# Four-tap convolution of three gate jobs: from TensorE to ScalarE and VectorE, with the step's VectorE work laid out over other rows

**Trace summary.** The page is one execution under the profiler, slowest core; times in us unless marked ns, Lnnn a source line. Parts: engine busy times, 40 slices in busy tenths (PEclk is TensorE's granted clock), DMA queues, the critical chain, the costliest instruction groups (busy, mean ns, idle before and its releaser), DMA issues.

```text
span 918.8 us, 13719 instructions; the slowest of 8 cores (910.0 to 918.8 us)
## 1 busy us (share of the span) xinstructions
PE 823.8 (90%) x4580; PEld 448.3 (49%) x4580; DVE 478.6 (52%) x764; ACT 431.2 (47%) x670; POOL 63.0 (7%) x67
## 2 busy tenths in 40 slices
PE   1872999899978898889999999999999999999994
PEld 0430455445544664445555555554555545555552
DVE  6478457677549476555225741267422684225223
ACT  2595445775766857653146431474314743143100
POOL 0000000000001001020001200012000120001000
PEclk9976899999999999999999999999999999999998
DMA  8898259989966789999446964469744597455242
GB/s 244 172 245 148 53 94 224 140 129 146 160 174 95 148 115 264 287 205 294 141 141 184 263 233 140 149 185 255 235 147 153 164 217 265 148 173 168 89 147 76
DMA packets 64418, 161.03 MB, mean 175 GB/s; under 512 B 15968, under 2 KB 49248, under 8 KB 52064
## 3 DMA queue, kind: packets, MB, share of 16 engines
q1 hardware_dynamic: 56688, 137.66, 52.1%
q0 software_dynamic: 7664, 22.51, 18.3%
HBM read 161.00 MB, written 34.25 MB: 213 GB/s over the span
## 4 chain that ended last, share of the span: by engine, by line
PE 70%; DMA 11%; DVE 8%; ACT 5%; issue 4%; SPq 1%; DVEq 0%; ACTq 0%
PE ps L658 23%; PE ps L639 19%; PE ps L415 11%; PE ps L537 5%; DMA wup_b<-r 3%; PE ps L393 3%; DVE ti L1151 3%; PE ps L433 2%; DMA r<-wup_b 2%; PE ps L452 2%; DMA yc_spill<-xall 2%; DMA r<-w_in_a 2%; PE ps L472 2%; DMA gg_spill<-r 1%; PE ps L482 1%
## 5 line engine op out<-in xcount | busy, mean ns | idle before, releaser
L639 PE MATMUL ps<-hn,r 128*128 128x428 bf16 (+1 forms) x1280 | 237.0, 345 | 5.0 <-ACT hn L866 2.9
L658 PE MATMUL ps<-r 128*128 128x428 bf16 (+1 forms) x1280 | 233.3, 341 | 5.9 <-DVE r L1467 5.9
L639 PEld LDWEIGHTS ps<-hn,r 128*128 128x128 bf16 x1280 | 125.5, 98 | 111.7 <-issue 10.8
L658 PEld LDWEIGHTS ps<-r 128*128 128x128 bf16 x1280 | 124.0, 97 | 112.7 <-issue 8.2
L1030 ACT ACTIVATE r<-ps 128x428 f32<-128x428 f32 (+1 forms) x160 | 81.9, 521 | 129.7 <-PE ps L639 111.1
L1467 DVE TENSOR_TENSOR r<-ps,r 128x428 bf16<-128x428 f32 (+1 forms) x120 | 70.8, 596 | 102.0 <-ACT r L1030 102.0
L415 PE MATMUL ps<-hn,r 128*128 128x428 bf16 (+2 forms) x480 | 92.1, 346 | 1.5 <-DVE r L1205 1.3
L1563 POOL TENSOR_TENSOR r<-r 128x428 bf16<-128x428 f32 (+1 forms) x40 | 48.6, 1215 | 482.4 <-ACT r L1030 482.4
L415 PEld LDWEIGHTS ps<-hn,r 128*128 128x128 bf16 x480 | 47.2, 99 | 41.7 <-issue 3.8
L1315 DVE TENSOR_TENSOR ps<-ps,rsH 128x428 f32<-128x428 f32 (+1 forms) x24 | 14.6, 610 | 90.0 <-PE ps L658 90.0
L537 PE MATMUL ps<-r 128*128 128x428 bf16 (+1 forms) x320 | 58.2, 341 | 1.6 <-DVE r L1194 1.6
(11 more groups left out here) (136 smaller groups left out, 865.7 us busy)
## 6 DMA issues: line engine op xcount, KB each, us to landing
r<-wdn_b SPq DMA_DIRECT2D x40, 1024.0 KB, 5.5
r<-wup_b SPq DMA_DIRECT2D x36, 1024.0 KB, 6.3
xall<-xT SPq DMA_DIRECT2D x8, 1712.0 KB, 16.3
wdn_b<-w_dn POOLq DMA_DIRECT2D x8, 1024.0 KB, 16.3
r<-w_in_b SPq DMA_DIRECT2D x8, 768.0 KB, 12.5
yT<-xall SPq DMA_DIRECT2D x3, 1712.0 KB, 16.0
wup_b<-w_up POOLq DMA_DIRECT2D x4, 1024.0 KB, 12.0
r<-w_up POOLq DMA_DIRECT2D x4, 1024.0 KB, 17.6
```

Of the source, the lines that this page charges most:

```text
L639: ins = e.matmul(b[:, :n], lhsT=wu[U % 4][:, k, mi * 128:(mi + 1) * 128], rhs=hn[:, k, :n], start=(k == 0), stop=(k == 7))
L658: ins = e.matmul(b[:, :n], lhsT=wd[(U + 2) % 3][:, k, :], rhs=hT[:, k, :n], start=(k == 0), stop=(k == 31))
```

**Old kernel.**

| what | value |
|---|---|
| median of 3 runs | 924.73 us |
| the profiled execution's own time | 920.29 us |
| its span on the slowest core | 918.8 us |
| PE busy | 823.8 us (90%), 4580 matmuls |
| DVE busy | 478.6 us (52%) |
| ACT busy | 431.2 us (47%) |
| POOL busy | 63.0 us (7%) |
| granted TensorE clock of the eight cores | 0.965 to 0.974 |

**Task.**

```python
def _layer(x, ...):
    hn = _rmsnorm(x, norm_mix)
    xr, gate, glu_v, glu_g = jnp.split(hn @ w_in, ...)
    xr_c, new_conv = _causal_dwconv(xr, conv_state, rnn_conv_w, rnn_conv_b)   # 4 taps, 512 channels
    hr, new_h = _rglru(xr_c, h_state, w_gate_r, b_gate_r, w_gate_i, b_gate_i, rglru_lambda)
    y_rnn = hr * jax.nn.gelu(gate)
    ...
    mix = jnp.concatenate([_rmsnorm(y_rnn, out_norm_rnn), _rmsnorm(y_conv, out_norm_conv)], axis=-1)
    x = x + mix @ w_out
    hm = _rmsnorm(x, norm_mlp)
    x = x + jnp.square(jax.nn.relu(hm @ w_up)) @ w_down

def _causal_dwconv(x, state, w, b):
    xpad = jnp.concatenate([state, x], axis=1)
    return depthwise_conv(xpad, w) + b, xpad[:, -(w.shape[0] - 1):]
```

**Modification.** For jobs 7 to 9, ScalarE computes the first tap with the bias straight from the bf16 input in SBUF, VectorE adds the other three taps in place, each waiting for the one before, and casts. The 16 matmuls and their four banks go. The four channel groups stand at rows 2, 5, 8 and 11. The final norm of the job before moves from rows 11 and 13 to 13, 14, 16 and 17; ScalarE's square root from row 26 to 23, and later pieces of the chain move too. In the DMA queue, the store of the finished job and the load of the next input stand one row group later.

```diff
+TAPS_AT = [2, 5, 8, 11]
+FINAL_AT = [13, 14, 16, 17]
 # TensorE
-                    if g == 0 and more and c > 0:
-                        conv4(c + 6)
 # ScalarE
+            def conv_tap0(r, j):
+                if j == 0:
+                    e.wait_ge(v_y, r - NP)
+                    e.wait_ge(v_tx, r)
+                    e.wait_ge(d_lxr[r % 2], ...)
+                for o, n, i in pieces(r - NP, 4):
+                    ins = e.activation(out=xc[:, j, o:o + n], in_=xrb[r % 2][:, j, 1 + i:1 + i + n], func=AF.Identity, scale=cv(CV_RW + 4 * j), bias=cv(CV_CB + j))
+                ins.then_inc(a_xc, 1)
-                    if 5 <= f <= 8 and more and c > 0:
-                        conv_bias(r, f - 5)
+                    if f in TAPS_AT and more and c > 0:
+                        conv_tap0(r, TAPS_AT.index(f))
-                    if f == 26 and more:
+                    if f == 23 and more:
                         sqrt_m(r)
 # VectorE
+            def conv_taps(r, j):
+                e.wait_ge(a_xc, 4 * r + j + 1)
+                for k in range(1, 4):
+                    for o, n, i in pieces(r - NP, 4):
+                        ins = e.scalar_tensor_tensor(out=xc[:, j, o:o + n], in0=xrb[r % 2][:, j, 1 + k + i:1 + k + i + n], scalar=cv(CV_RW + 4 * j + k),
+                                                     in1=xc[:, j, o:o + n], op0=ALU.mult, op1=ALU.add)
+                    ins.then_inc(v_ct, 1)
+                    e.wait_ge(v_ct, 12 * (r - NP - 2) + 3 * j + k)
+                n = job_n(r)
+                e.tensor_copy(out=xcb[:, j, :n], in_=xc[:, j, :n]).then_inc(v_xcb, 1)
-                    if 5 <= f <= 8 and more:
+                    if 5 <= f <= 8 and c == 0:
                         conv_cast(r, f - 5)
-                    if f == 9 and more:
+                    if f in TAPS_AT and more and c > 0:
+                        conv_taps(r, TAPS_AT.index(f))
+                    if f == 12 and more:
                         tail_x(r)
-                    if f == 11 and c > 0:
-                        final_norm(c - 1, range(0, 4))
-                    if f == 13 and c > 0:
-                        final_norm(c - 1, range(4, 8))
+                    if f in FINAL_AT and c > 0:
+                        k = 2 * FINAL_AT.index(f)
+                        final_norm(c - 1, range(k, k + 2))
+                    if f == 24 and more:
+                        gate_b(r, 0)
                     if f == 26 and more:
-                        gate_b(r, 0)
-                    if f == 27 and more:
                         scan(r, 0)
                     if f == 28 and more:
                         scan(r, 2)
+                    if f == 30 and more:
+                        y_rnn(c + 1)
                     if f == 31 and more:
-                        y_rnn(c + 1)
                         mix_c(c + 1)
 # DMA queue
-                    if g == 4 and c > 0:
+                    if g == 5 and c > 0:
                         store_y(c - 1, 0, 8)
-                    if g == 6 and c > 0 and more:
+                    if g == 7 and c > 0 and more:
                         e.wait_ge(d_y[(c - 1) % 2], 16 * ((c - 1) // 2 + 1))
                         load_x(c + 1)
```

More of the change, by code:

```diff
@@ L254, in build_program @@
             "a_lnK a_rK a_yrsq a_lnR a_rR a_hn a_sqM a_lnM a_rsM a_relu a_sqF a_lnF a_rsF")
-        (v_tw, v_wph, v_a2, v_tx, v_sub, v_sy, v_mxc, v_tv, v_tb, v_ini, v_dr, v_wa, v_wb, v_sqp, v_xrp, v_xcb, v_u, v_b, v_sc, v_hc, v_flag, v_xrh, v_stx, v_var, v_vn, v_sg, v_stv, v_glu, v_hn, v_yc,
+        (v_tw, v_wph, v_a2, v_tx, v_sub, v_sy, v_mxc, v_tv, v_tb, v_ini, v_dr, v_wa, v_wb, v_sqp, v_xrp, v_xcb, v_u, v_b, v_sc, v_hc, v_flag, v_xrh, v_stx, v_ct, v_var, v_vn, v_sg, v_stv, v_glu, v_hn, v_yc,
          v_vcb, v_y, v_sth, v_mix, v_x1, v_dns, v_dn, v_fin, v_h2) = sems(
-            "v_turnw v_wph v_a2 v_tail_x v_sub v_ysq v_mix_c v_turn v_back v_init v_dr v_fold_wa v_fold_wb v_sqP v_xrP v_xcb v_u v_b v_scan v_hcar v_flag v_xrH v_state_x v_var v_vnorm v_sigmoid30 v_state_v "
+            "v_turnw v_wph v_a2 v_tail_x v_sub v_ysq v_mix_c v_turn v_back v_init v_dr v_fold_wa v_fold_wb v_sqP v_xrP v_xcb v_u v_b v_scan v_hcar v_flag v_xrH v_state_x v_conv4_tap v_var v_vnorm v_sigmoid30 v_state_v "
             "v_glu v_hn v_yconv v_vcb v_y v_state_h v_mix v_x1 v_down_scaled v_down v_final v_h2")
@@ L344, in build_program @@
                 tiles += [(("up", F), (g_h2, F // 4 + 1) if f % 4 == 3 else (v_h2, nh2(F)))]
-                if f == 3 and more and c > 0:
-                    tiles += t_conv4(c + 6)
                 if f == 11 and c == 0:
@@ L736, in conv_bias @@
                     ins = e.activation(out=xc[:, j, o:o + n], in_=b[:, i:i + n], func=AF.Identity, bias=cv(CV_CB + j))
+                ins.then_inc(a_xc, 1)
[3 more added lines that the diff above has]
+                    e.wait_ge(v_tx, r)
+                    e.wait_ge(d_lxr[r % 2], 16 * ((r - NP) // 2 + 1) if r < NR - 1 else 16 * ((r - NP) // 2 + 2))
+                for o, n, i in pieces(r - NP, 4):
+                    ins = e.activation(out=xc[:, j, o:o + n], in_=xrb[r % 2][:, j, 1 + i:1 + i + n], func=AF.Identity, scale=cv(CV_RW + 4 * j), bias=cv(CV_CB + j))
                 ins.then_inc(a_xc, 1)
@@ L1600, in load_xr @@
                 e.wait_ge(d_sxr, 16 * (c + 1))
-                e.wait_ge(p_c4, 4 * (NP + c - 1))
+                if c < NM - 1:
+                    e.wait_ge(p_c4, 4 * (NP + c - 1))
+                else:
+                    e.wait_ge(v_ct, 12)
                 e.wait_ge(v_tx, NP + c - 1)
```

**After the run.** The edit saved 1.5% of the run time.

The kernel became faster: 908.72 us (median of 4 runs, 906.72 to 914.77) against 923.9 us before. The ratio is 0.9851, with a 95% interval of 0.9819 to 0.9884. Forecast were 916 us, between 911.5 and 921. The profiled execution took 906.72 us (before 920.29), with a span of 905.2 us (before 918.8), and granted clocks of 0.965 to 0.972 on its eight cores.

A forecast was written before the change was run, and what follows sets the result against it. The prediction took TensorE to bound the main loop: 924.73 us less 8.7 us of convolution matmuls gave 916.0 us, with nothing net for the waits at the end of the up rows; range 911.5 to 921 us.

The forecast's parts named there:

- TensorE sets the pace: Main loop: TensorE's listed waits come to only 5.2 us from 440 to 920 us, so its work bounds the loop.
- the convolution's matmuls come off its path in full: Steps 1 to 3, between two groups of up rows: 16 matmuls of 2.91 us leave TensorE's path per step, 8.7 us together.
- the step that let two effects cancel: End of the up rows: 4.2 us of down-matmul waits taken as unchanged, an earlier chain offsetting a fuller VectorE queue.
- The second effect: End of the up rows: the fuller VectorE queue before them lengthens the down matmuls' wait; no size of its own.
- the first effect: End of the up rows: earlier square root, gate product and scan shorten the down matmuls' wait; no size of its own.
- VectorE can take the added work: Up rows: VectorE is filled but keeps up; its 19.1 us of waiting for relu exceeds the 8.8 us added per step.
- its price: VectorE's twelve multiply-adds per step, priced at 736 ns each from the final norm's like operation: at most 8.8 us.
- the forecast's own prices: VectorE in the up rows: tap group with cast 2.7 us, relu multiply 0.60 us, against three TensorE rows of 4.35 us.
- less room than forecast: DMA queue: store and load one row group later were expected to have room before the input is needed; no size given.

**Why the prediction fell short.**

The main cause of the measured outcome: TensorE sets the pace of the main loop, and the change gives it two things in steps 1 to 3, which compute the gates for jobs 7 to 9. First, 48 convolution matmuls leave its path, 8.7 us by their durations before (2.90 to 2.93 us a step). With the convolution moved and the chain's last pieces (square root, gate product, scans, product with the gelu) left at their old rows, the three steps became 9.1 us shorter. Second, the square root three rows earlier ends the waits of the down matmuls, which follow a step's 32 up rows, for VectorE's last relu multiplies; moved alone in the kernel before, it made the same steps 4.7 us shorter. Together that is 13.8 us. The whole change measured 13.1 us in these steps on the slowest core and 13.4 to 13.5 us on the seven others, and a ratio of 0.9851.

- That TensorE sets the pace and that the convolution's matmuls come off its path in full was right: 8.7 us expected, 9.1 us measured.
- What failed is the step that let two effects cancel: earlier square root, gate product and scan would shorten the wait at the end of the up rows, and the fuller VectorE queue ahead of them would lengthen it by as much. The second effect had no number of its own, and it is not there. With the taps added and the last pieces at their old rows, the down matmuls waited 4.0 us in three steps, against 4.2 us before. So the first effect came through whole, 4.7 us, and was left out of the sum. With it the forecast would have been 924.73 - 8.7 - 4.7 = 911.3 us, where 908.72 us were measured; by the ratio that is 923.9 x 0.9851 = 910.1 us, and its interval, 907.2 to 913.2 us, holds the 911.3.
- Why the queue ahead did not matter can be read from the traces. Before, VectorE still waited 1.12 us for the relu of row 26 in step 2, so it had caught up by then, whatever it had done ten rows earlier. With the taps and the old rows it waited 0.84 us at the same row. Lateness at the end began after that, with the 2.42 us in which VectorE stood before the gate product until ScalarE had loaded a table and taken the square root.
- That VectorE can take the added work was right, but its price was not a bound. Priced at 736 ns each and at most 8.8 us a step, the multiply-adds took 758 ns and 9.1 us in step 2. In step 3 they took 11.7 us: job 9 is cut into pieces of 364 and 64 columns, so there are 24 of them. Even there little came of it: on five of the eight cores TensorE waited about 0.15 us for a relu multiply behind the last taps. By the forecast's own prices a tap group and three relu multiplies take 2.7 + 3 x 0.60 = 4.5 us in three rows of 4.35 us, a little too much to keep up; the rows behind took that up, and nothing of it reached the end of the up rows.
- The fourth wait of before, 5.9 - 4.2 = 1.7 us in step 0, went as well but bought nothing that shows. There the chain runs through a DMA, and TensorE waits for what comes behind it: on the eight cores step 1 begins at 459.6 to 466.5 us before and at 457.7 to 466.4 us after.
- The store of the finished job and the load of the next input, one row group later, had less room than forecast. VectorE waited for the input at most 0.5 us on any core before, and 2.6 to 16.3 us in three steps after. Of the 16.3 us, on the slowest core, 0.3 us reached TensorE. No run moved the two alone. With only the last pieces moved it was up to 4.4 us, so the shorter steps have a part in it.

ScalarE and VectorE work off their queues in program order, and that is how a wait at one operation is passed on to another that needs nothing from it: the last multiplies of before had their relu ready and ran behind product and scans. The Trainium skill says the same of these queues (PSUM — Partial Sum Buffer, Engine vs sequencer instructions: they are strict FIFO); the trace agrees, with the last two multiplies running together at 637.64 us, directly behind the scans and a small copy.

**What to carry to other kernels.**

Where a busy engine waits for another at the end of a stage, follow the late operations back to the nearest place before them where their engine stood still. Here it was one wait of 2.42 us, six rows before the end, and moving what it waited for, on another engine, was worth over a third of the gain. Do not offset an earlier start by more work ahead of it without looking whether the queue runs empty in between: here it did, and the work ahead cost nothing at the end. What counted was how far before the end the wait fell: at row 26 it reached TensorE, and at row 24, with the square root three rows earlier, VectorE caught up in time.

**What the runs showed that was not expected.**

- With the square root alone three rows earlier, VectorE's waiting did not go, it moved: 2.42 us before the gate product became 2.24 us for the relu that now stands behind the square root. Three rows earlier there was time to catch up, and TensorE never saw it.
- A switch of ScalarE's table cost its load, 1.28 us: the relu before it ended at about 626.29 us, the load began at 626.31, and the square root began at 627.60 us, where the load ended. The Trainium skill (ScalarE: Activation LUTs, What ACT_TABLE_LOAD costs) gives about 1283 ns for the load, and the trace agrees (39 loads, mean 1283 ns). It adds a drain of about 1380 ns for every switch; these rows show none, so here the switch is taken at 1.28 us.
- With the store of the finished job no longer ahead of them in the queue, the four loads of the stored conv branch were issued within 2.80 us, before within 11.42 us (core 2 in both, step 2). Over all cores, the three kernels with the store ahead took 7.9 to 13.7 us for it, and the two with the store behind 2.7 to 4.7 us; in these two the convolution has moved as well.

```profile
619.66 11.42 SPq L1617 DMA_DIRECT2D xcb<-yc_spill  x4
```

```profile
603.71 2.80 SPq L1642 DMA_DIRECT2D xcb<-yc_spill  x4
```
